# Query norm sums as two fp32r products of split squares, in a hybrid attention layer

### What does this kernel compute?

```python
def _rmsnorm(x, g):
    xf = x.astype(jnp.float32)
    y = xf * lax.rsqrt(jnp.mean(xf * xf, axis=-1, keepdims=True) + EPS)
    return (y * g.astype(jnp.float32)).astype(x.dtype)

qa, ka, va, qb, kb, vb, rb, a1, ga, gb = jnp.split(h @ w_in, SPLIT_POINTS, axis=-1)
qa = _rmsnorm(qa.reshape(B, T, N_HEADS_A, HEAD_DIM_A), g_q)
ka = _rmsnorm(ka.reshape(B, T, N_KV_A, HEAD_DIM_A), g_k)
```

### What does the change do?

The squares of the query tiles, and of them alone, are split like every other operand: ACT copies `sq` into an fp32r tensor `sq_hi`, behind the scaled copy and ahead of the weight's high part, and VectorE subtracts it from `sq` into `sq_lo`, as the first thing in its iteration n + 1, ahead of the weight's low part. TensorE then makes two fp32r products with `head_ones` for each half (high, low) instead of one fp32 product, behind chunk 5 of tile n + 1 instead of chunk 3, and waits for `sq_lo` ahead of them. `head_ones` becomes an fp32r tensor, filled through `rs` by one more VectorE copy; the key tiles read it as fp32 as before. `sq_hi` and `sq_lo` are single buffers: ACT waits for the last query tile's sums before it writes. To make room, `rbu` shares memory with `sq_lo`, and `wa2` and `lab` with buffers that are written later.

```diff
@@ tensors
-        head_ones = tensor(mix, "head_ones", [P, P])
+        head_ones = tensor(mix, "head_ones", [P, P], F32R)
+        sq_hi = tensor(mix, "sq_hi", [P, T], F32R)
+        squares = ExitStack()
+        sq_lo = tensor(squares, "sq_lo", [P, T], F32R)
+        squares.close()
+        rbu = tensor(mix, "rbu", [P, T])
@@ TensorE, second_use
+                    if n in NORM_TILES:
+                        pe.wait_ge(sq_lo_ok, norm_tiles_before(n) + 1)
                     for b in range(2):
-                        mm = pe.matmul(ps[:, 512 * b:512 * b + TH], head_ones[:, :],
-                                       sq[:, n % 2, b * TH:(b + 1) * TH], start=True, stop=True)
+                        o, cols = ps[:, 512 * b:512 * b + TH], slice(b * TH, (b + 1) * TH)
+                        if n in NORM_TILES:
+                            pe.matmul(o, head_ones[:, :], sq_hi[:, cols], start=True, stop=False)
+                            mm = pe.matmul(o, head_ones[:, :], sq_lo[:, cols], start=False, stop=True)
+                        else:
+                            mm = pe.matmul(o, head_ones[:, :].bitcast(F32), sq[:, n % 2, cols],
+                                           start=True, stop=True)
@@
             for n in POST_TILES:
-                put(n + 1, 3, second_use, n)
+                put(n + 1, 5 if n in NORM_TILES else 3, second_use, n)
@@ ACT, read_out
                     act.activation(h2(raw[:, s, :]), ps, ACT.Copy, scale=param[:, g:g + 1]).then_inc(set_free[s], 1)
+                    if norm_tiles_before(n):
+                        act.wait_ge(post_done, POST_TILES.index(NORM_TILES[norm_tiles_before(n) - 1]) + 1)
+                    if n in NORM_TILES:
+                        act.activation(sq_hi[:, :], sq[:, s, :], ACT.Copy).then_inc(sq_hi_ok, 1)
@@ VectorE, setup
-            link(dve.memset(head_ones[:, :], 0.0))
-            dve.memset(head_ones[0:HD, 0:HD], 1.0)
-            dve.memset(head_ones[HD:P, HD:P], 1.0)
+            link(dve.memset(rs[:, 0:P], 0.0))
+            dve.memset(rs[0:HD, 0:HD], 1.0)
+            link(dve.memset(rs[HD:P, HD:P], 1.0))
+            dve.tensor_copy(head_ones[:, :], rs[:, 0:P])
@@ VectorE, loop
+            def square_low_part(n):
+
+                dve.wait_ge(sq_hi_ok, norm_tiles_before(n) + 1)
+                dve.tensor_tensor(sq_lo[:, :], sq[:, n % 2, :], sq_hi[:, :].bitcast(F32),
+                                  ALU.subtract).then_inc(sq_lo_ok, 1)
@@
+                if n - 1 in NORM_TILES:
+                    square_low_part(n - 1)
                 if RING <= n + 2 < HANDOVER:
                     weight_low_part(n + 2)
```

More of the change, by code:

```diff
@@ L125, with norm_tiles_before @@
 POST_TILES = [n for n in range(N_IN) if USES[n] == 2]
+NORM_TILES = [n for n in POST_TILES if IN_TILES[n][0] == "qA"]
+def norm_tiles_before(n):
+    return sum(m < n for m in NORM_TILES)
 def gemms(n):
@@ L233, in mixer_program @@
         Sin = tensor(gla, "Sin", [P, HEADS_B, DV])
-        wa2 = tensor(gla, "wa2", [P, HEADS_B * DK])
         prow = tensor(gla, "prow", [24, P])
@@ L239, in mixer_program @@
         reset = tensor(gla, "reset", [P, NJ, P + 1])
-        lab = tensor(gla, "lab", [P, NJ, P + 1])
         a1T = tensor(gla, "a1T", [P, T])
@@ L256, in mixer_program @@
         vB = tensor(gla, "vB", [P, 2, NJ, DV])
+        gates = ExitStack()
+        wa2 = tensor(gates, "wa2", [P, HEADS_B * DK])
+        lab = tensor(gates, "lab", [P, NJ, P + 1])
+        gates.close()
         Ssmp = tensor(gla, "Ssmp", [P, 2, DV])
@@ L268, in mixer_program @@
         th = tensor(att_mem, "th", [P, 2, T])
-        rbu = tensor(att_mem, "rbu", [P, T])
         mx = tensor(att_mem, "mx", [P, NB, GH])
@@ L385, in mixer_program @@
         gla_sum = sem("gla_sum")
+        sq_hi_ok = sem("sq_hi_ok")
+        sq_lo_ok = sem("sq_lo_ok")
         gla_ssq = sem("gla_ssq")
```

### Where does the old version spend its time?

The page is one execution under the profiler, slowest core; times in us unless marked ns, Lnnn a source line. Parts: engine busy times, 40 slices in busy tenths (PEclk is TensorE's granted clock), DMA queues, the critical chain, the costliest instruction groups (busy, mean ns, idle before and its releaser), DMA issues.

```text
span 894.0 us, 17248 instructions
## 1 busy us (share of the span) xinstructions
PE 875.1 (98%) x7061; PEld 848.2 (95%) x7061; DVE 579.7 (65%) x1156; ACT 414.0 (46%) x757; POOL 197.3 (22%) x131
## 2 busy tenths in 40 slices
PE   8989999999999999999999989999999999999998
PEld 7989999989998999999999989999999999999997
DVE  6773666676885436565556899973379853699722
ACT  6732443534554454545444575542155541366421
POOL 2200000000002323232324213235122153222350
PEclk9999999999999999999999999999999999999999
DMA  8531222121523121212107469853288723888322
GB/s 277 154 90 53 67 76 71 48 83 40 138 71 95 49 71 49 73 48 72 48 25 207 118 131 194 177 147 97 69 191 180 168 85 100 173 177 164 94 80 63
DMA packets 151028, 96.38 MB, mean 108 GB/s; under 512 B 5008, under 2 KB 140646, under 8 KB 150822
## 3 DMA queue, kind: packets, MB, share of 16 engines
q1 hardware_dynamic: 136326, 74.96, 29.3%
q0 software_dynamic: 9504, 17.31, 12.5%
q10 hardware_dynamic: 5120, 3.02, 1.2%
HBM read 71.45 MB, written 5.83 MB: 86 GB/s over the span
## 4 chain that ended last, share of the span: by engine, by line
PE 85%; DVE 9%; ACT 3%; issue 2%; DMA 2%; POOL 0%; DVEq 0%; SPq 0%; POOLq 0%
PE G L654 17%; PE G L656 16%; PE G L655 16%; PE X L933 4%; PE X L935 4%; PE X L936 4%; PE G L933 4%; PE G L935 4%; PE G L936 4%; PE X L864 2%; PE X L848 2%; PE X L833 2%; PE X L786 1%; PE X L774 1%; DVE w_lo L1786 1%
## 5 line engine op out<-in xcount | busy, mean ns | idle before, releaser
L654 PE MATMUL G<-h_hi,w_hi 128*128 128x272 f32 x1280 | 381.4, 298 | 3.4 <-DVE vB L1678 1.9
L656 PE MATMUL G<-h_hi,w_lo 128*128 128x272 f32 x1280 | 370.8, 290 | 0.0
L655 PE MATMUL G<-h_lo,w_hi 128*128 128x272 f32 x1280 | 369.2, 288 | 0.0
L654 PEld LDWEIGHTS G<-h_hi,w_hi 128*128 128x128 f32 x1280 | 241.6, 189 | 11.0 <-issue 7.0
L655 PEld LDWEIGHTS G<-h_lo,w_hi 128*128 128x128 f32 x1280 | 241.8, 189 | 0.8
L594 POOL TENSOR_TENSOR w_lo<-wraw,w_hi 128x1024 fp32r<-128x1024 f32 x54 | 138.4, 2570 | 470.7 <-DVE w_lo L1786 247.2
L656 PEld LDWEIGHTS G<-h_hi,w_lo 128*128 128x128 f32 x1280 | 241.3, 189 | 0.0
L1066 ACT ACTIVATE w_hi<-wraw 128x1024 fp32r<-128x1024 f32 (+1 forms) x129 | 134.5, 1045 | 60.6 <-PE G L656 35.2
L1266 ACT ACTIVATE prob<-prob,nm 128x256 f32<-128x256 f32 (+2 forms) x80 | 36.7, 460 | 64.4 <-DVE sd L1719 64.4
L2054 DVE TENSOR_TENSOR rs<-G,rv 128x544 f32<-128x544 f32 x23 | 16.7, 725 | 75.6 <-PE G L656 75.6
L1393 ACT ACTIVATE sq<-sq 128x544 f32<-128x544 f32 x22 | 14.5, 658 | 98.9 <-DVE sq L1941 98.9
(11 more groups left out here) (322 smaller groups left out, 1819.2 us busy)
## 6 DMA issues: line engine op xcount, KB each, us to landing
wraw<-in_w_in_dram SPq DMA_DIRECT2D x52, 512.0 KB
wraw<-in_w_gate_dram SPq DMA_DIRECT2D x22, 512.0 KB
wraw<-in_w_up_dram SPq DMA_DIRECT2D x22, 512.0 KB
csum<-csum POOLq DMA_DIRECT2D x44, 256.0 KB, 5.2
wraw<-in_w_down_dram SPq DMA_DIRECT2D x16, 448.0 KB
wraw<-csum POOLq DMA_DIRECT2D x22, 256.0 KB, 3.5
wraw<-in_w_out_dram SPq DMA_DIRECT2D x8, 512.0 KB
wraw<-in_w_down_dram SPq DMA_DIRECT2D x8, 512.0 KB
```

The source lines that it names most:

```text
L654: pe.matmul(o, w_hi[:, slot, kc, :], b_hi[:, kc, cols], start=(kc == 0), stop=False)
L655: pe.matmul(o, w_hi[:, slot, kc, :], b_lo[:, kc, cols], start=False, stop=False)
L656: mm = pe.matmul(o, w_lo[:, slot, kc, :], b_hi[:, kc, cols], start=False, stop=(kc == last))
```

### How long did it take before?

| | us |
|---|---|
| median of 3 runs (lowest, highest) | 895.72 (894.04, 898.93) |
| the profiled execution | 896.06 |
| its span, first to last instruction | 894.0 |
| TensorE matmuls in flight | 875.1 (98% of the span) |
| VectorE busy | 579.7 (65%) |
| ACT busy | 414.0 (46%) |
| GpSimd busy | 197.3 (22%) |

### Faster or slower?

Change in run time: +0.24%.

| | before | after |
|---|---|---|
| median of 18 runs each, us | 896.83 | 899.26 |
| lowest, highest | 894.04, 898.93 | 896.73, 900.65 |
| ratio after to before, 95% interval | | 1.0024 (1.0016 to 1.0033) |
| the profiled execution, us (span) | 896.06 (894.0) | 897.56 (895.4) |

The changed kernel takes 2.4 us more. The profiled execution shows 1.4 us of it in the span. The first group is the head of the page of the changed kernel (busy us, share, instructions), to be held against the earlier trace rows. The second is its groups of VectorE instructions over the query tiles, to be held against the earlier trace rows.

The account below looks back on a forecast made before the run. It took TensorE to bound the query tiles, at 6.97 us each, and VectorE after the change, at 6.94. Lateness of 1.8 us plus a 1.7 us clock fall on 895.72 gave 899.2 us, range 895.5 to 901.5.

Parts of the forecast that it names:

- What bounds the stage: Query tiles 21 to 28: VectorE's round grows from 6.29 to 6.94 us, passing TensorE's 6.52, so VectorE sets the pace.
- TensorE's price: Norm sums on TensorE: four fp32r matmuls take 0.50 us instead of 0.95, gaining 0.45 us a tile, 3.6 in eight.
- Cover on ACT: ACT's new copy takes 0.64 us; sq_hi is ready 3.9 us after rv, VectorE asks at 5.15: 1.25 us of cover.
- The hand-off: Subtraction to sum to rv: 1.65 us against 1.78, slack 0.13; the rival that it doesn't fit, 901.6 us, chance 0.05.
- TensorE's first wait: In tile 22 TensorE waits 1.8 us for sq_lo at the first sum, some 0.4 to 0.6 at each later one.
- Who meets the lateness: First attention units: VectorE comes 1.8 us late, TensorE's wait for sd grows from 0.93 to about 2.8 us.
- The clock: After the 2.8 us wait for sd, TensorE's granted clock falls, costing 1.7 us, taken at three to one.
- The rival of two further falls: The clock falls after tile 22's wait too, passing on 1.3 us more: 900.5 us, chance 0.23.
- The sum: Whole kernel: 1.8 us of lateness plus 1.7 us of clock, 3.5 us slower, 899.2 us; chance 0.40.

Follow-up runs that it names:

- e2: The changed kernel with squares split as in the change, but TensorE summing the unsplit squares in fp32 behind chunk 3: 897.95 us, ratio 1.0021.
- e5: The changed kernel without the low part of the squares: no subtraction on VectorE, no product with sq_lo; 893.26 us, ratio 0.9966.
- e10: The kernel before with the low parts of weight tiles 32 and 33 moved, on VectorE, behind the maxima of units 0 and 1: 894.49 us, ratio 0.9980.
- e9: e4 with the low parts of weight tiles 32 and 33 moved, on VectorE, behind the maxima of units 0 and 1: 893.42 us, ratio 0.9967.
- e6: The kernel before with the query tiles' fp32 sums behind chunk 5 instead of chunk 3, nothing split: 898.77 us, ratio 1.0025.
- e11: The changed kernel with the low parts of weight tiles 32 and 33 moved, on VectorE, behind the maxima of units 0 and 1: 895.19 us, ratio 0.9986.
- e4: The changed kernel with VectorE reordered: weight's low part behind the bias rows, next tile's subtraction ahead of the product into qAT; 896.35 us, ratio 1.0000.
- e7: The changed kernel with GpSimd instead of VectorE making the low parts of weight tiles 32 and 33: 898.98 us, ratio 1.0031.
- e8: e4 with GpSimd instead of VectorE making the low parts of weight tiles 32 and 33: 898.89 us, ratio 1.0026.
- e12: The changed kernel with the subtraction of squares on GpSimd instead of VectorE: 902.60 us, ratio 1.0067.

### Why was the prediction right, and where not?

- *What bounds the stage.* Right. The round of 6.29 us with 0.65 added gave 6.94; it was 6.94, 6.93 and, once, 7.06 at the key transposes. `rv` of tile 28 was forecast 1.8 us late and was 1.7.
- *TensorE's price.* Right: four weight loads from 228.90 to 229.40 us, 0.50 us. The 48 products of a tile take 6.05 us, not the 6.02 of my sum, so the saving is 0.42 us a tile, 3.4 us in eight. That it is worth nothing in this order was shown by e2. That the subtraction takes it was shown by e5, but not that all of it would come without: e5's TensorE tile is 0.67 us shorter than before, 5.4 us in eight, and 3.1 us come out, with VectorE at its own round of 6.29. Against e10, e9 keeps 2.15 us of it at the transposes.
- *Cover on ACT.* Right. `sq_hi` takes 0.65 us and ends at 226.56, VectorE asks for it at 227.81, 1.25 us later.
- *The hand-off.* Sum to `rv` takes 0.82 us (228.90 to 229.72), forecast 0.79; `sq_lo` to TensorE 0.15. Its slack of 0.13 us held.
- *TensorE's first wait.* 1.5 us on its matmuls, 1.7 on its weight loads, forecast 1.8; later ones 0.20 to 0.34 on the loads, forecast 0.4 to 0.6.
- *Who meets the lateness.* Right: 2.52 us of wait for `sd`, forecast 2.8, and TensorE 1.7 us late behind it. e6 and e11 show from both sides that this is where the lateness costs.
- *The clock.* This is the term that was mis-sized. I took 1.7 us for a fall behind that wait as the likeliest case. A second fall is there in two thirds of the executions only (12 of 18), against one in six before (15 of 90), and the one that was profiled has none. By these shares the falls add 0.5 x 1.7 = 0.85 us, an estimate, where I had 1.7. I had one fall and one stop without a fall to go by, and took the length of the wait for what decides; e6 has a fall at that same stop. The rival of two further falls needs three with the one near 57 us, a clock of 0.993 or 0.994, and none of 18 is below 0.995. e11 has the wait in tile 22 and no clock under 0.997 in 12 executions.
- *The sum.* I forecast 3.5 us and measured 2.4: about 1.7 of lateness, for which I had 1.8, and the rest, some 0.7, of the clock. That 899.2 stands beside a measured 899.26 is luck by 1.1 us: the three runs of before that I had were lower than its median of 18.

What stays open is what brings a fall. e4 waits 2.9 us and e5 2.4 at the same place with few falls (2 of 11, 1 of 6), e7 waits 2.58 with none in 8; after, e2 and e6 wait 1.9 to 2.5 with many, e8 2.58 with 7 of 10. e8's and e12's traces show their second fall there (at 279 and 282 us). e9 has no such wait and still 4 of 7 at 0.996 or less, at a cost of no more than 1 us between its medians. The length of the wait alone doesn't decide, and I have no run that tells what does.

### What carries over to other kernels?

Price a change on the busiest engine against the shortest round of the second one, read from a place where that engine had nothing to wait for: here 6.29 us under 6.97 left 0.68 us, and one subtraction of 0.65 took it. An engine that has slack within a stage can still be what the next stage waits for, and then its last result counts, not its pace; look for instructions on its way that can stand in a wait of its own, before buying time elsewhere. And before work goes to an idle GpSimd, ask what VectorE does in the same microseconds, and look for an instruction that already takes longer than its like.

### What did the runs show of the hardware?

GpSimd's two-tensor subtractions held up VectorE's instructions from SBUF until they ended: 0.49 us became 2.27, 0.72 became 2.81, 0.73 became 1.77. VectorE's instruction ends 0.35 to 0.59 us after GpSimd's in these pairs, a little under its own length. The small instruction of the maximum, 0.16 us by itself, became 1.03 to 1.17 and ended with GpSimd's. The instructions of the same maximum ahead of it, which read the scores from PSUM, kept their 0.42 us under that subtraction (274.80 to 276.25 us in the kernel before). I had expected some slowing in e7, and not that it would give back more than was taken away.
